# A state-space mixer reordered, with its spreading pieces on ScalarE and its gathering pieces on GpSimd

### Which function is being tuned?

```python
u = h @ w_in                                    # 512 x 1024
# 64 groups of 16 channels, 64 complex states each, chunks of 128 steps
bu = einsum("tbgc,gpc->tbgp", u_chunk, bb)      # real and imaginary
s  = associative_scan(_ssm_combine, (a, bu))    # x[t] = a x[t-1] + bu[t]
x  = s + pw * x0
y  = einsum(x_r, c_re) - einsum(x_i, c_im)
y  = y + d_skip * u
val, gate = split(gelu(y) @ w_glu)
x  = x + val * sigmoid(gate)
```

### What does the change do?

Each engine's place for some steps in the loop is another. ScalarE splits the weights of the next pass before it finishes group `i-2`, not after. All sixteen spreading pieces are ScalarE's, all sixteen gathering pieces GpSimd's, in an order in which most neighbours share no rows; ScalarE waits for the sixteen before it writes `a_hi`. VectorE takes the skip sum of group `i-2` ahead of the state product of group `i-1`, and the final norm of the first block (`final_form`) moves from the mixer loop into the GLU loop. The load of `spread2` moves behind the last `h_fin`.

```diff
     def mixer_states_pe(e, m):
         e.wait_ge(vl_ok, 2 * m + 2)
-        e.wait_ge(ut_a, 10 * m + 10)
-        e.wait_ge(ut_p, 6 * m + 6)
+        e.wait_ge(ut_a, 16 * m + 16)
...
-    def spread_pool(e, m):
-        for i, (q, j) in enumerate(POOL_PIECES):
...
     def spread_act(e, m):
-        for q, j in ACT_PIECES:
-            dst, src = spread_at(m, q, j)
-            e.activation(dst, src, ACT.Copy).then_inc(ut_a, 1)
+        for q in range(4):
+            for j in range(4):
+                dst, src = spread_at(m, q, j)
+                e.activation(dst, src, ACT.Copy).then_inc(ut_a, 1)
+
+    DIAGONAL = [(q, (q + d) % 4) for d in (0, 2, 1, 3) for q in ((0, 2, 1, 3) if d % 2 else (0, 1, 2, 3))]
...
         e.activation(g, g, ACT.Gelu_apprx_tanh).then_inc(ge_ok, 1)
         e.wait_ge(ge_ok, m + 1)
         ge(e, g_lo, m - 1)
-        for q, j in ACT_PIECES:
-            dst, src = gather_at(m, q, j)
-            e.activation(dst, src, ACT.Copy).then_inc(un_a, 1)
-        e.wait_ge(un_a, 10 * m + 10)
-        e.wait_ge(un_p, 6 * m + 6)
+        e.wait_ge(un_p, 16 * m + 16)
         e.activation(a_hi[:, m, :], sq[:, m % 2, 0:SEQ], ACT.Copy).then_inc(g_hi, 1)

     def mixer_back_pool(e, m):
...
-        for i, (q, j) in enumerate(POOL_PIECES):
-            ge(e, un_p, 6 * m + i - 1)
+        for i, (q, j) in enumerate(DIAGONAL):
+            ge(e, un_p, 16 * m + i - (i > 0 and not set(DIAGONAL[i]) & set(DIAGONAL[i - 1])))
             dst, src = gather_at(m, q, j)
             e.tensor_copy(dst, src).then_inc(un_p, 1)
-        e.wait_ge(un_p, 6 * m + 6)
+        e.wait_ge(un_p, 16 * m + 16)
...
     # ScalarE
+        split_ahead(e, Unit(U_SSM), split_hi)
         for i in range(KT + 2):
             if i < KT:
                 u = Unit(U_SSM + i)
-                split_ahead(e, u, split_hi)
...
                 spread_act(e, i)
                 mixer_front_act(e, i)
+                if i + 1 < KT:
+                    split_ahead(e, u.ahead(1), split_hi)
             if i >= 2:
                 mixer_back_act(e, i - 2)
...
     # VectorE
             if 1 <= i <= KT:
                 mixer_scan_dve(e, i - 1)
-                mixer_states_dve(e, i - 1)
-                final_form(i - 1)
             if i >= 2:
                 mixer_out_dve(e, i - 2)
+            if 1 <= i <= KT:
+                mixer_states_dve(e, i - 1)
             if i >= 3:
                 mixer_lo_dve(e, i - 3)
...
             split_ahead(e, u.ahead(1), split_lo)
+            if m == 0:
+                final_form(0)
+            e.wait_ge(h_fin, m + 1)
             glu_dve(e, u, m)
+            if m + 1 < KT:
+                final_form(m + 1)
```

More of the change, by code:

```diff
@@ L342, in build @@
     ut_a = sem("ut_a")
-    ut_p = sem("ut_p")
     par_v = sem("par_v")
@@ L366, in build @@
     ge_ok = sem("ge_ok")
-    un_a = sem("un_a")
     un_p = sem("un_p")
@@ L1362, in mixer_front_act @@
             e.activation(t_l[32 * j:32 * j + 32, m % 2, :, 32 * j:P], g[:, :, 0:P - 32 * j], ACT.Copy).then_inc(tl_ok, 1)
-    POOL_PIECES = ((0, 2), (1, 3), (2, 2), (3, 3), (1, 2), (0, 3))
-    ACT_PIECES = [(q, j) for q in range(4) for j in range(4) if (q, j) not in POOL_PIECES]
     def spread_act(e, m):
-        for q, j in ACT_PIECES:
-            dst, src = spread_at(m, q, j)
-            e.activation(dst, src, ACT.Copy).then_inc(ut_a, 1)
-    def spread_pool(e, m):
-        for i, (q, j) in enumerate(POOL_PIECES):
-            ge(e, ut_p, 6 * m + i - 1)
-            dst, src = spread_at(m, q, j)
-            e.tensor_copy(dst, src).then_inc(ut_p, 1)
+        for q in range(4):
[3 more added lines that the diff above has]
+    DIAGONAL = [(q, (q + d) % 4) for d in (0, 2, 1, 3) for q in ((0, 2, 1, 3) if d % 2 else (0, 1, 2, 3))]
     def gather_at(m, q, j):
@@ L1923, in _ @@
         for m in range(KT):
-            ge(e, ut_p, 6 * m)
+            ge(e, ut_a, 16 * m)
             decay_pool(e, m)
@@ L1927, in _ @@
             e.wait_ge(unit_ev, U_SSM + m + 1)
-            spread_pool(e, m)
             if m == 0:
@@ L1942, in _ @@
         e.wait_ge(g_lo, 8)
-        e.dma_start(spread2[:, :], A["spread"]).then_inc(tab_in, 16)
         e.dma_start(p_raw[:, :, :], A["pT"][:, 0, :, :]).then_inc(p_in, 16)
@@ L1948, in _ @@
         e.wait_ge(h_fin, 16)
+        e.dma_start(spread2[:, :], A["spread"]).then_inc(tab_in, 16)
         e.dma_start(onehot, A["onehot"]).then_inc(tab_in, 16)
@@ L2159, in _ @@
                 e.wait_ge(unit_mm, u.n(1))
-                ge(e, ut_a, 10 * (i - 1))
-                ge(e, ut_p, 6 * (i - 1))
+                ge(e, ut_a, 16 * (i - 1))
                 e.tensor_tensor(st_u[:, i % 2, :], ps[:, i % 2, :], rstd[:, 0:SEQ], ALU.mult).then_inc(unit_ev, 1)
```

### What did one profiled run look like?

How to read it: one execution, slowest core, us unless ns; L and a number is a source line. 1 busy time by engine, 2 the same in 40 slices (tenths; PEclk the granted TensorE clock), 3 DMA queues, 4 the chain that set the end, 5 groups by cost and what they waited for, 6 DMA issues and landing times.

```text
span 2179.8 us, 26612 instructions
## 1 busy us (share of the span) xinstructions
PE 2060.7 (95%) x9680; PEld 1639.1 (75%) x9680; DVE 1228.5 (56%) x1695; ACT 814.5 (37%) x1245; POOL 452.2 (21%) x626
## 2 busy tenths in 40 slices
PE   8999999999999777999999989999887999999988
PEld 8998688888887666877887868655574877878877
DVE  4445355656356665466557456634486477476555
ACT  4323232222135664344334235422264344243233
POOL 3200039999724331100000001101100100000010
PEclk9999699999999987999999999999898999999999
DMA  4222023264532321222323223221100322223232
GB/s 148 88 71 69 10 87 107 87 227 154 180 134 88 113 99 50 97 78 88 115 77 101 86 93 107 79 73 59 63 25 6 97 77 94 90 97 106 78 106 97
DMA packets 54866, 201.69 MB, mean 93 GB/s; under 512 B 6438, under 2 KB 6950, under 8 KB 53740
## 3 DMA queue, kind: packets, MB, share of 16 engines
q1 hardware_dynamic: 47132, 166.39, 22.9%
q0 software_dynamic: 7632, 33.91, 4.4%
HBM read 184.51 MB, written 15.77 MB: 92 GB/s over the span
## 4 chain that ended last, share of the span: by engine, by line
PE 84%; DVE 10%; ACT 3%; issue 2%; DMA 1%; POOLq 0%; POOL 0%; SPq 0%; DVEq 0%; ACTq 0%
PE ps L440 67%; PE ps L612 6%; PE ps L762 2%; PE ps L572 1%; ACT sq L1391 1%; PE ps L833 1%; PE ps L554 1%; DVE t L1779 1%; PE ps L1755 1%; DVE t L1415 1%; PE ps L819 1%; DVE t L1119 0%; DVE rstd L535 0%; DVE t L564 0%; DVE t L1122 0%
## 5 line engine op out<-in xcount | busy, mean ns | idle before, releaser
L426 DVE TENSOR_TENSOR w_lo<-raw,w_hi 128x1024 fp32r<-128x1024 f32 x308 | 401.6, 1306 | 211.5 <-ACT w_hi L422 211.4
L440 PE MATMUL ps<-x_hi,w_hi 128*128 128x512 f32 x1280 | 511.9, 400 | 2.7 <-DVE w_lo L426 2.6
L440 PE MATMUL ps<-x_lo,w_hi 128*128 128x512 f32 x1280 | 507.6, 397 | 0.0
L440 PE MATMUL ps<-x_hi,w_lo 128*128 128x512 f32 x1280 | 505.3, 395 | 0.0
L422 ACT ACTIVATE w_hi<-raw 128x1024 fp32r<-128x1024 f32 x308 | 321.5, 1048 | 216.6 <-DMA raw<-in_wstream 134.0
L440 PE MATMUL ps<-a_hi,w_hi 128*128 128x512 f32 x864 | 346.6, 401 | 10.6 <-DVE pp L1595 4.8
L440 PE MATMUL ps<-a_lo,w_hi 128*128 128x512 f32 x864 | 343.8, 398 | 0.0
L440 PE MATMUL ps<-a_hi,w_lo 128*128 128x512 f32 x864 | 343.6, 398 | 0.0
L440 PEld LDWEIGHTS ps<-x_hi,w_hi 128*128 128x128 f32 x1280 | 241.5, 189 | 83.8 <-issue 22.5
L440 PEld LDWEIGHTS ps<-x_hi,w_lo 128*128 128x128 f32 x1280 | 241.6, 189 | 55.5
L440 PEld LDWEIGHTS ps<-x_lo,w_hi 128*128 128x128 f32 x1280 | 241.2, 188 | 55.1 <-issue 1.2
(11 more groups left out here) (360 smaller groups left out, 2564.5 us busy)
## 6 DMA issues: line engine op xcount, KB each, us to landing
raw<-in_wstream SPq DMA_DIRECT2D x308, 512.0 KB, 3.3
ev<-mix_ev POOLq DMA_DIRECT2D x8, 1024.0 KB, 5.1
mix_cp<-c_p POOLq DMA_DIRECT2D x8, 640.0 KB, 3.5
cp<-mix_cp POOLq DMA_DIRECT2D x8, 640.0 KB, 6.1
mix_ev<-v_b POOLq DMA_DIRECT2D x8, 512.0 KB, 3.6
fall<-fall POOLq DMA_DIRECT2D x4, 544.0 KB, 5.2
h<-in_xT SPq DMA_DIRECT2D x4, 528.0 KB, 7.1
mix_ev<-e_r POOLq DMA_DIRECT2D x1, 2048.0 KB, 10.1
```

The costliest lines, as they stand in the source:

```text
L426: e.tensor_tensor(w_lo[:, u.slot, :], raw[:, u.c % 2, :], w_hi[:, u.slot, :], ALU.subtract)\
L440: last = e.matmul(ps[:, bank, :], wt[:, u.slot, w], x[:, k0 + k, 0:SEQ], start=(k == 0 and n == 0), stop=(k == kt - 1 and n == 2))
```

### How fast was the old version?

| | |
|---|---|
| time, median of three runs | 2179.4 us (2178.49 to 2179.46) |
| the profiled execution: its time, and its span in the trace | 2181.64 us, 2179.8 us |
| busy over the whole span: TensorE, VectorE, ScalarE, GpSimd | 95%, 56%, 37%, 21% |
| mixer, 720 to 800 us (four stretches of 20 us): TensorE, VectorE, ScalarE, GpSimd | 59.7, 55.3, 51.6, 26.3 us busy of 80 |
| granted clock there | 0.95, 0.93, 0.84, 0.84 |
| starts of `st_u` (L2162) in the chain of waits | 725.61, 746.49, 767.34, 788.20, 809.05 us |
| last `a_lo` (L1435) of the mixer; first product of the GLU that needs it | 847.25 us; 848.00 us |

### What was predicted before the run?

No engine full; order sets the pace, through a new ScalarE ring waiting for GpSimd's gather: 12.3 plus about 8.0, about 20.3 us a group. Steady groups -3, edges +4 and +1.5: +2.5 us, forecast 2182 us, range 2175 to 2189.

### What happened to the run time?

New time over old: 1.0086, so slower.

The changed kernel takes 2196.94 us (median of four, 2196.02 to 2198.82), against 2179.43 us for the kernel before: ratio 1.0086, 95% interval 1.0074 to 1.0099, 17.5 us or 0.9% slower, clear of the noise. The forecast was 2182 us, 2175 to 2189. The profiled execution took 2196.02 us, its span is 2193.8 us.

What follows compares the result with a forecast made beforehand.

Steps and rivals of the forecast that it cites:

- ScalarE's ring: Mixer: ScalarE waits in program order for all sixteen GpSimd pieces before a_hi and the next spread; 12.3 us plus gather.
- the forecast 20.3: Mixer, steady state: one group costs about 20.3 us instead of 20.86, from 12.3 us plus a gather of about 8.0.
- The old ring: Mixer before, VectorE and ScalarE: skip sum, GELU, ten gather pieces, a_hi, split, then w_lo and next st_u; 20.86 us a group.
- The part of the ring outside the gather: ScalarE: spread 7.2, front copies 2.7, split 1.0, GELU 0.65, a_hi 0.6, hand-overs 0.15; 12.3 us in all.
- four or five pieces that wait for the one just before: GpSimd's gather: with a slowed first piece, these waits raise it from 7.3 us to about 8.0.
- a slowed first piece: GpSimd's gather: first piece slowed by a busy VectorE, as in the 3.26 us row; part of 7.3 becoming about 8.0.
- 3 us less: Mixer: five steady groups at about 20.3 us instead of 20.86 gain about 3 us.
- Edges: Mixer's first groups and end: third group 3 us later, its gather 1 us more, end about 1.5 longer; +4 and +1.5.
- the 1 us: Third group: its gather also waits on GpSimd for the state product, 1 us.
- The other side: GpSimd pieces at bare 0.40 us: gather 6.5, ring 18.8, whole near 2174 us, faster; chance of faster 0.16.

### Why was the prediction wrong?

The measured 2196.94 us lies 15 us above the forecast of 2182. Main cause: sixteen gathering pieces on GpSimd alone stand in ScalarE's ring, and in the new order they run beside VectorE's scan and state product, which stretch them from about 7.4 us to 11.03 us in four of the eight groups, and to between 8.3 and 9.9 us in three more. With VectorE held back until the gather was over, by one wait more, the gather took 7.5 us and the kernel 2183.25 us. Neither the number of pieces nor TensorE and the loads do it: with the same sixteen pieces in the old order of steps, beside an idle VectorE, a TensorE busy for 5.75 us and DMA engines at 52%, the gather took 7.36 us. That the run with VectorE held back lies so near the forecast is partly chance: there the gather also begins about 0.6 us late, behind GpSimd's two load issues, so its group of 20.39 us equals the forecast 20.3 by another sum.

Step by step:

- *The old ring breaks, and ScalarE's program order makes a new one: spread, front copies, split, GELU, gather on GpSimd, `a_hi`.* Right. The chain of waits now goes through the gather, and ScalarE idles 11.21 us a group in front of `a_hi`. The part of the ring outside the gather was put at 12.3 us and measures 12.2.
- *The gather is 7.3 us, with four or five pieces that wait for the one just before and a slowed first piece about 8.0.* This is the step that failed: it is 11.03 us. The waits between the pieces cost nothing (the last gather, with the same waits, takes 7.29 us, 0.456 a piece, the pace of the six gathering pieces before). The first piece is indeed slowed, to 0.94 us beside VectorE's `w_lo`, about 0.5 us more. What the sum had at nothing are nine later pieces, which run beside the scan, the sums and the state product and take about 3 us longer. The prediction had seen that VectorE would get its next group some 8 us earlier, and put no price on what VectorE then does beside the gather. A steady group takes 23.25 us instead of the 20.3 forecast: from the third spread to the last, five groups, 116.62 us against 104.34 before, 12.3 us longer, where 3 us less had been forecast. These 15 us are nearly the whole error. The forecast was a small loss only by its edges; for the steady groups its sign was wrong.
- *Edges: third group 3 us later, its gather 1 us later still, the end some 1.5 us longer.* Right in size but for the 1 us: from the first spread to the third takes 3.3 us longer (26.50 against 23.20), and from the last spread to the last `a_lo` 2.3 us longer (39.77 against 37.48); the first gather begins 0.07 us after GELU, so it waits for nothing else. What no term had: from the last `a_lo` on, the profiled execution is 2.9 us shorter (1329.7 against 1332.6). With the new order but ten and six pieces as before it is about 4.5 us shorter there, with the old order and the pieces divided as in the change under 0.2; it goes with the order, and no run shows by which step.
- *The other side: pieces at a bare 0.40 us, 2174 us.* No run showed pieces closer than about 0.45 us.

The warning stood in the trace before and was misread. Of GpSimd's six spreading pieces, which took 3.26 us where six gathering ones took 2.72, the slow one was taken to be the first. The timeline of the kernel before, GpSimd alone, shows it as the last of the six:

```profile
749.14 0.41 POOL L1376 COPY u_t<-st_u 32x128 f32<-32x128 f32 x1
...
749.61 0.95 POOL L1376 COPY u_t<-st_u 32x128 f32<-32x128 f32 x1
```

VectorE's timeline of the same kernel at that moment:

```profile
748.88 0.68 DVE L1122 TENSOR_TENSOR t<-ev,ps 128x512 f32<-128x512 f32 x1
...
749.60 0.69 DVE L1124 TENSOR_TENSOR t<-t 128x512 f32<-128x512 f32 x1
```

Beside the product that reads PSUM (`ps`) a piece takes 0.41 us; the one that starts with the sum of two SBUF tiles takes 0.95. In the changed kernel the same split runs through one gather. GpSimd's timeline there, in stretches:

```profile
742.96 0.94 POOL L1389 COPY sq<-u_t 32x128 f32<-32x128 f32 x1 [7.24 <-ACT u_t L1377]
...
744.42 2.29 POOL L1389 COPY sq<-u_t 32x128 f32<-32x128 f32 x5
...
746.77 0.86 POOL L1389 COPY sq<-u_t 32x128 f32<-32x128 f32 x1
...
748.37 1.25 POOL L1389 COPY sq<-u_t 32x128 f32<-32x128 f32 x1
749.68 1.09 POOL L1389 COPY sq<-u_t 32x128 f32<-32x128 f32 x1
...
752.66 0.63 POOL L1389 COPY sq<-u_t 32x128 f32<-32x128 f32 x1
```

The first takes 0.94 us beside `w_lo`, a difference of two SBUF tiles (742.41 to 743.63). Then it is five pieces in 2.29 us beside the four products that read PSUM (744.15 to 746.62), then 0.86 beside the sums of two SBUF tiles, 1.25 and 1.09 beside the two scans (748.18 to 750.57; by their starts these two lie 1.31 us apart), 0.63 beside the products of two SBUF tiles. The last nine pieces take 7.22 us (746.77 to 753.99), 0.80 each. Had the question been which VectorE instructions the gather's new place would meet, rather than how many pieces had been slow at the old one, the answer was there: `w_lo`, both scans, the sums and most of the state product.

The Trainium skill, in SBUF — State Buffer, section "SBUF: two separate sides", says that VectorE and GpSimd share one port pair as an exclusive lock, taken by a VectorE instruction with two SBUF inputs against a GpSimd instruction that reads SBUF. The trace agrees on which instructions meet: 0.41 us beside a product with one operand in PSUM, 0.95 beside a sum with both in SBUF.

The order of the change was not at fault. The new order with the old ten and six pieces took 2144.06 us, a ratio of 0.9845 to the kernel before; the old order with the new division, sixteen spreading pieces on ScalarE and sixteen gathering ones on GpSimd, took 2201.53, a ratio of 1.0105. The division costs about 23 us in the old order, where the gather is uncontended and simply longer than ScalarE's ten pieces (7.36 against 4.50 us), and about 53 us in the new one (2196.94 against 2144.06). There the group is 23.25 us instead of 14.9: 6.4 us from the gather (11.03 against 4.58, of which about 3.6 is contention) and 2.6 from the spread (7.15 against 4.50), less 0.7 by which the 14.9 us ring is itself longer than its parts. This split is added up from rows; no run moved the spread or the gather alone. Contention is what separates the measured time from the forecast; the longer serial gather and spread are what keep even an uncontended version from the order's own gain.

### What carries over to other kernels?

Moving work to an idle engine does not by itself shorten anything if the engine it came from then waits for it in program order: add up the ring that is left, with the moved piece in it. Take the moved piece's duration from rows in which the neighbours do what they will do at its new place; for GpSimd this means reading which VectorE instructions run beside it and where their operands lie. When an order frees one engine, look at what that engine will now run beside.

### What did the runs show of the hardware?

- A 32x128 fp32 copy on GpSimd takes 0.40 us, and in a row of them one starts every 0.46 us when undisturbed (beside a busy TensorE and DMA engines at 99% too); beside a VectorE scan with both operands in SBUF a single one took 1.25 us. Sixteen took 7.29 us beside an almost idle VectorE, and 11.03 to 11.46 us beside scans and state product.
- The holding works in both directions: VectorE's 128x512 products of two SBUF tiles, 0.68 us alone, took 0.77 us beside GpSimd's pieces, and a difference of two, 0.69 us alone, took 0.98 us beside GpSimd's 128x508 copy.
- Waiting for the piece just before, instead of the one before that, cost nothing on GpSimd: 0.456 us a piece over sixteen of which four wait so (7.29 us), 0.453 over six that do not (2.72 us).
